# Last pair's tokens read from SBUF, combined tokens split in two steps, and three reorderings in a two-layer trunk

### What is the reference?

```python
def reference(x, positions, norm_gain, pool_w, pool_scale, ret_w_in, ...):
    for layer in range(2):
        gains = norm_gain[layer]
        h = rms_norm(x, gains[0])
        m = pool_mixer(h, ...) if layer == 0 else retention(h, ...)
        x = x + rms_norm(m, gains[1])
        h = rms_norm(x, gains[2])
        f = conv_glu(h, mlp_w_up[layer], mlp_conv_w[layer], mlp_conv_b[layer], mlp_w_down[layer])
        x = x + rms_norm(f, gains[3])
    return x

def conv_glu(h, w_up, conv_w, conv_b, w_down):      # w_up 1024 x 5632, w_down 2816 x 1024
    u = h @ w_up
    c = conv_b + sum(shift(u, 2 - tap) * conv_w[tap] for tap in range(3))
    gate, val = split(c, 2)
    return (silu(gate) * val) @ w_down
```

### Which lines change?

The last pair's operands of three steps (the last step of products 1, 6 and 7) are read from the SBUF tiles that hold them, so that their stores and loads are left out; the other late stores of that pair wait for 22 steps in place of 11, and one gain row is loaded after step 33. The combined tokens are split into high and low parts first for three of four token tiles, then for the last. In channel tile 3 the split of the next weights and the gated product move behind the sum of the second-half columns. In layer 1, the splits of the token tiles stand behind other steps, and the third head's decay is loaded behind the first four token tiles.

```diff
--- before.py
+++ after.py
@@ -65,7 +65,7 @@
 
 
 
-H_TILES = {("k", 7): (0, 1, 2, 3), ("gate", 0): (4,), ("gate", 1): (5,), ("gate", 2): (6,), ("gate", 3): (7,)}
+H_TILES = {("k", 7): (0, 1, 2), ("gate", 0): (3,), ("gate", 1): (4,), ("gate", 2): (5,), ("gate", 3): (6, 7)}
 
 SLICE_STEPS = ("k", "q", "gate", "value", "out")
 STEPS = layer_two_steps()
@@ -74,7 +74,7 @@
 BLOCK_PRODUCTS = (1, 6, 7, 5, 4, 2, 3)
 DIFFERENCE_STEPS = [5 + 3 * j // 2 for j in range(KD)]
 STEPS_DOWN = KD * len(BLOCK_PRODUCTS)
-LATE_STORES = 11
+LATE_STORES = 2 * KD
 TOKEN_SUMS_STEP = 5
 RET0 = DOWN0 + STEPS_DOWN
 SLICE_OF = {}
@@ -211,6 +211,11 @@
     return BLOCK_PRODUCTS[n // KD], n % KD
 
 
+def last_pair_kept(n):
+
+    return n in (KD - 1, 2 * KD - 1, 3 * KD - 1)
+
+
 def difference_made(n):
 
     return n in DIFFERENCE_STEPS
@@ -221,7 +226,7 @@
     if not DOWN0 <= s < RET0:
         return 1
     product, _ = down_step(s - DOWN0)
-    return 1 + (product not in (6, 7)) + 2 * difference_made(s - DOWN0)
+    return (not last_pair_kept(s - DOWN0)) + (product not in (6, 7)) + 2 * difference_made(s - DOWN0)
 
 
 def raw_level(s):
@@ -485,6 +490,8 @@
         def first_turn_bank(t):
             return 6 if t in (TH + 1, TH + 3) else 4
 
+        FIRST_TILES, LAST_TILE = slice(0, (TH - 1) * P), slice((TH - 1) * P, HALF)
+
         def turn_bank(t):
             return (0, 2, 0, 2, 4, 6, 4, 6)[t]
 
@@ -494,12 +501,26 @@
         def mix_bank(t):
             return 4 if t == 1 else 0
 
+        def tokens_of(n):
+
+            if not last_pair_kept(n):
+                return raw_of(DOWN0 + n)[:, 0:HALF]
+            return {KD - 1: conv[0][:, 0, HALF:], 2 * KD - 1: conv[1][:, 1, 0:HALF], 3 * KD - 1: conv[0][:, 1, HALF:]}[n]
+
+        def wait_last_tokens(eng, n):
+
+            if n == KD - 1:
+                eng.wait_ge(mult_done, FT - 1)
+            elif last_pair_kept(n):
+                eng.wait_ge(sums_made, sums_by(TOKEN_SUMS_STEP - 1) + 1)
+
         def resident(product, k):
 
             return (w_difference if product == 7 else w_column)[:, k, :]
 
         EVEN_STORES, ODD_STORES = 5 * 16, 3 * 16
-        ALL_EVEN, ALL_ODD = EVEN_STORES * (KD - 1) + 2 * 16, ODD_STORES * (KD - 1) + 2 * 16
+        ALL_EVEN, ALL_ODD = EVEN_STORES * (KD - 1), ODD_STORES * (KD - 1) + 2 * 16
+        ALL_SUMS = 32 * (KD - 1) + 16
         PRODUCTS = 6
         MADE1, MADE6, MADE7, MADE5, MADE4, MADE2 = range(1, PRODUCTS + 1)
         QUADS = 5
@@ -696,17 +717,20 @@
                 tokens = {1: g_scr[2 * k][:, second_half], 6: sum_scr[2][k], 7: sum_scr[3][k], 5: sum_scr[1][k],
                           4: g_scr[2 * k + 1][:, first_half], 2: g_scr[2 * k + 1][:, second_half],
                           3: sum_scr[4][k]}[product]
-                if product == 1:
-                    sp.wait_ge(g_stored[0], EVEN_STORES * k + (64 if k < KD - 1 else 16))
+                if last_pair_kept(n):
+                    pass
+                elif product == 1:
+                    sp.wait_ge(g_stored[0], EVEN_STORES * k + 64)
                 elif product == 6:
-                    sp.wait_ge(sums_stored, 32 * k + (16 if k < KD - 1 else 32))
+                    sp.wait_ge(sums_stored, 32 * k + 16)
                 elif product == 7:
-                    sp.wait_ge(g_stored[0], EVEN_STORES * (k + 1) if k < KD - 1 else ALL_EVEN)
+                    sp.wait_ge(g_stored[0], EVEN_STORES * (k + 1))
                 elif product in (5, 4, 2):
                     sp.wait_ge(g_stored[1], ODD_STORES * (k + 1) if k < KD - 1 else ALL_ODD)
                 else:
-                    sp.wait_ge(sums_stored, 32 * k + 32)
-                sp.dma_start(raw[:, first_half], tokens).then_inc(full, 16)
+                    sp.wait_ge(sums_stored, 32 * k + 32 if k < KD - 1 else ALL_SUMS)
+                if not last_pair_kept(n):
+                    sp.dma_start(raw[:, first_half], tokens).then_inc(full, 16)
                 if n == 0:
                     wait_product(sp, FT - 1, MADE7)
                 if n == 4:
@@ -790,10 +814,10 @@
                 j, half0, half1 = i // 2, slice(0, HALF), slice(HALF, SEQ)
                 src = conv[i % 2][:, 0, :]
                 pool.wait_ge(mult_done, i + 1)
+                if i == FT - 2:
+                    return
                 if i % 2 == 0:
                     pool.dma_start(g_scr[i][:, half1], src[:, half1]).then_inc(g_stored[0], 16)
-                    if i == FT - 2:
-                        return
                     pool.dma_start(sum_scr[3][j], src[:, half0]).then_inc(g_stored[0], 16)
                     pool.dma_start(sum_scr[1][j], src[:, half0]).then_inc(g_stored[0], 16)
                     pool.dma_start(sum_scr[2][j], src[:, half1]).then_inc(g_stored[0], 16)
@@ -804,9 +828,7 @@
                     even, odd = conv[0][:, 1, :], conv[1][:, 1, :]
                     pool.wait_ge(sums_made, sums_by(TOKEN_SUMS_STEP - 1) + 1)
                     pool.wait_ge(slice_done, DOWN0 + LATE_STORES)
-                    pool.dma_start(sum_scr[2][j], odd[:, half0]).then_inc(sums_stored, 16)
                     pool.dma_start(sum_scr[4][j], odd[:, half1]).then_inc(sums_stored, 16)
-                    pool.dma_start(sum_scr[3][j], even[:, half1]).then_inc(g_stored[0], 16)
                     pool.dma_start(g_scr[i], src).then_inc(g_stored[1], 16)
                     pool.dma_start(sum_scr[1][j], even[:, half0]).then_inc(g_stored[1], 16)
                     return
@@ -878,14 +900,14 @@
             pool.wait_ge(ang_stored, 32 * (SEQ // AW))
             pool.wait_ge(g_stored[0], ALL_EVEN)
             pool.wait_ge(g_stored[1], ALL_ODD)
-            pool.wait_ge(sums_stored, 32 * KD)
+            pool.wait_ge(sums_stored, ALL_SUMS)
             for q in x_stored:
                 pool.wait_ge(q, 16 * TH)
             for t in range(TH):
                 pool.wait_ge(slice_done, DOWN0 + 2 * KD + 2 * t)
                 pool.dma_start(x_st0[:, t, :], x_scr[t]).then_inc(x_in[t], 16)
+            pool.wait_ge(slice_done, DOWN0 + 3 * KD)
             pool.dma_start(gain_post[:, :], row(norm_gain[0, 3])).then_inc(gain_in, 16)
-            pool.wait_ge(slice_done, DOWN0 + 3 * KD)
             pool.dma_start(gain_pre[:, :], row(norm_gain[1, 0])).then_inc(gain_in, 16)
 
             def keep_h(t, src):
@@ -925,7 +947,7 @@
 
             load_decay(0)
             for step, j in STEPS:
-                if step == "scores" and j < HEADS - 1:
+                if step == "scores" and j < HEADS - 1 and j != 1:
                     load_decay(j + 1)
                 if (step, j) == ("k", 2 * HEADS - 1):
 
@@ -935,6 +957,7 @@
                         if t == 0:
                             pool.wait_ge(half_keyed, 1)
                         if t == TH:
+                            load_decay(2)
                             pool.wait_ge(slice_done, SLICE_OF[step, j] + 1)
                             pool.wait_ge(own_done, 1)
                         pool.dma_start(h_f[:, t, :], h_scr[t]).then_inc(x_in[t], 16)
@@ -1459,8 +1482,9 @@
                     i, which = ((FT - 1, MADE6), (FT - 2, MADE2), (FT - 1, MADE2), (FT - 1, MADE4))[n]
                     wait_product(act, i, which)
                 wait_raw(act, DOWN0 + n)
+                wait_last_tokens(act, n)
                 if product in (1, 6, 7):
-                    run(hi[:, 0:HALF], raw[:, 0:HALF], ACT.Copy)
+                    run(hi[:, 0:HALF], tokens_of(n), ACT.Copy)
                 if product in (6, 5, 4):
                     act.wait_ge(sums_made, sums_by(n))
                 elif product == 7:
@@ -1554,8 +1578,8 @@
                 act.wait_ge(conv_done, 2 * i + (1 if i < CLASSIC else 2))
                 run(conv[i % 2][:, 0, :], conv[i % 2][:, 0, :], ACT.Silu).then_inc(silu_done, 1)
 
-            def high_tokens(n):
-                run(T_HI[n][:, :, :], T_F[n][:, :, :], ACT.Copy).then_inc(t_hi_done, 1)
+            def high_tokens(n, part):
+                run(T_HI[n][:, :, part], T_F[n][:, :, part], ACT.Copy).then_inc(t_hi_done, 1)
 
             def high_sums(i):
                 act.wait_ge(w_summed, 2 * (i - CLASSIC) + 1)
@@ -1576,11 +1600,12 @@
             split_w(2 * CLASSIC)
             act.wait_ge(pool_done, TT)
             act.wait_ge(x_stored[1], 16 * TH)
+            act.wait_ge(t_sum, TH - 1)
+            for n in (T2, T3, T1, T4):
+                high_tokens(n, FIRST_TILES)
             act.wait_ge(t_sum, TH)
-            high_tokens(T2)
-            high_tokens(T3)
-            high_tokens(T1)
-            high_tokens(T4)
+            for n in (T2, T3, T1, T4):
+                high_tokens(n, LAST_TILE)
 
             for i in range(CLASSIC, FT):
                 act.wait_ge(slice_done, 2 * i)
@@ -1849,8 +1874,9 @@
                 if n + 1 < STEPS_DOWN:
                     make_sums(n + 1)
                 dve.wait_ge(ring_hi_done, n + 1)
+                wait_last_tokens(dve, n)
                 if product in (1, 6, 7):
```

(14 more changed lines are left out.)

### Where does the old version spend its time?

One profiled execution on the slowest core, in us unless ns is written; L12 is line 12 of the kernel. 1 busy time (PEld: TensorE's weight loads), 2 busy tenths in 40 slices (PEclk: granted clock), 3 DMA queues, 4 the chain that ended last, 5 costly groups with the idle time before them and its releaser, 6 DMA issues.

```text
span 1123.2 us, 15762 instructions; the slowest of 8 cores (1109.2 to 1123.2 us)
## 1 busy us (share of the span) xinstructions
PE 1093.6 (97%) x6260; PEld 955.8 (85%) x6260; DVE 761.6 (68%) x958; ACT 479.2 (43%) x716; POOL 309.5 (28%) x333
## 2 busy tenths in 40 slices
PE   8999999999999999999899999999998999999998
PEld 6898778888888888887688888898888999999996
DVE  2799888989899898877666678983444201424367
ACT  3973444444444444434443347662116211124365
POOL 1459336644456355110000003110014000301220
PEclk9999999999999999999999999999999999999999
DMA  8631265555654745457858866853319526978891
GB/s 203 231 129 39 85 154 121 151 127 150 134 144 108 172 110 161 101 126 219 245 162 234 268 206 189 257 193 113 123 51 311 176 73 221 334 257 272 297 307 75
DMA packets 70328, 197.41 MB, mean 176 GB/s; under 512 B 8235, under 2 KB 9643, under 8 KB 70254
## 3 DMA queue, kind: packets, MB, share of 16 engines
q1 hardware_dynamic: 51454, 140.52, 39.7%
q0 software_dynamic: 18800, 55.88, 19.0%
HBM read 159.93 MB, written 41.68 MB: 179 GB/s over the span
## 4 chain that ended last, share of the span: by engine, by line
PE 75%; DVE 9%; DMA 6%; POOL 4%; ACT 3%; issue 1%; SPq 0%; DVEq 0%; POOLq 0%; ACTq 0%
PE ps L979 18%; PE ps L981 18%; PE ps L980 18%; PE ps L1261 15%; DMA w_raw<-in_weights 3%; DMA w_corner<-in_weights 2%; DVE ring_lo L1856 2%; DMA h_f<-h_scratch 1%; PE ps L1038 1%; PE ps L1303 1%; DVE conv L1965 1%; PE ps L1015 1%; PE ps L1070 1%; DVE t_lo L1986 1%; POOL t_f L772 1%
## 5 line engine op out<-in xcount | busy, mean ns | idle before, releaser
L979 PE MATMUL ps<-a_hi,w_hi 128*128 128x512 f32 (+1 forms) x416 | 149.6, 360 | 0.1
L980 PE MATMUL ps<-a_lo,w_hi 128*128 128x512 f32 (+1 forms) x416 | 148.3, 356 | 0.0
L981 PE MATMUL ps<-a_hi,w_lo 128*128 128x512 f32 (+1 forms) x416 | 148.3, 356 | 0.0
L979 PE MATMUL ps<-ring_hi 128*128 128x512 f32 x308 | 122.1, 396 | 8.1 <-DVE ring_lo L1854 7.4
L980 PE MATMUL ps<-ring_lo,ring_hi 128*128 128x512 f32 x308 | 120.9, 393 | 0.0
L981 PE MATMUL ps<-ring_hi,ring_lo 128*128 128x512 f32 x308 | 120.8, 392 | 0.0
L1965 DVE SCALAR_TENSOR_TENSOR conv<-u_t,cols,conv 128x1023 f32<-128x1023 f32 x80 | 103.4, 1292 | 18.8 <-ACT conv L1546 17.2
L979 PE MATMUL ps<-t_hi,sum_hi 128*128 128x512 f32 x240 | 93.5, 389 | 0.9 <-DVE t_lo L1986 0.9
L981 PE MATMUL ps<-t_hi,sum_lo 128*128 128x512 f32 x240 | 93.4, 389 | 0.0
L980 PE MATMUL ps<-t_lo,sum_hi 128*128 128x512 f32 x240 | 93.4, 389 | 0.0
L979 PEld LDWEIGHTS ps<-a_hi,w_hi 128*128 128x128 f32 x416 | 78.6, 189 | 11.6 <-issue 0.3
(11 more groups left out here) (318 smaller groups left out, 2570.8 us busy)
## 6 DMA issues: line engine op xcount, KB each, us to landing
w_raw<-in_weights SPq DMA_DIRECT2D x94, 512.0 KB, 4.8
raw_more<-in_weights SPq DMA_DIRECT2D x48, 512.0 KB, 6.6
sum_scratch<-conv POOLq DMA_DIRECT2D x64, 256.0 KB, 4.1
w_own<-in_weights SPq DMA_DIRECT2D x32, 512.0 KB, 7.2
w_raw<-sum_scratch SPq DMA_DIRECT2D x44, 256.0 KB, 3.7
w_raw<-in_weights SPq DMA_DIRECT2D x44, 256.0 KB, 4.6
w_raw<-g_scratch SPq DMA_DIRECT2D x33, 256.0 KB, 3.7
g_scratch<-conv POOLq DMA_DIRECT2D x11, 512.0 KB, 5.6
```

The costliest lines, as they stand in the source:

```text
L979: mm(dst, lhs[0], rhs[0], start=start, stop=False, skip_group_check=more)
L980: mm(dst, lhs[0], rhs[1], start=False, stop=False, skip_group_check=more)
L981: return mm(dst, lhs[1], rhs[0], start=False, stop=stop, skip_group_check=more)
```

### How long did it take before?

| what | value |
| --- | --- |
| median of 3 runs | 1125.9 us (1125.01 to 1185.35) |
| the profiled execution | 1125.06 us |
| its span on the slowest core (core 3) | 1123.2 us |
| spans of the 8 cores | 1109.2 to 1123.2 us |
| TensorE matmul busy | 1093.6 us, 97% of the span |
| weight loads, VectorE, ScalarE, GpSimd busy | 85%, 68%, 43%, 28% |
| DMA queue of SyncE, of GpSimd (share of 16 engines) | 39.7%, 19.0% |

### Faster or slower?

Run time went down by 1.0%.

Against runs of the kernel before on the same chip, the changed kernel takes 0.9896 of the time, 95% interval [0.9853, 0.9938]; on 1125.5 us (the mean of 1125.9 and 1125.01) that is 11.7 us less.

The account below looks back on a forecast made before the run. TensorE was taken to bound the kernel, busy for 1093.6 of 1123.2 us. The terms won 12 us together, with 3 us put against them, giving 1117 us, between 1111 and 1123; chance 0.95 within 2%.

Parts of the forecast that it names:

- Only TensorE's waits can be won: Whole kernel: the change removes no matmul and no split, so it can only win back waits of TensorE.
- Dropping and postponing the late stores: First layer's block products: was to win 4.5 us of TensorE's wait for low parts and about 1.5 us of clock dip.
- the long wait: First layer's block products: TensorE waits 4.9 us at once for low parts; 4.5 us of it expected to go.
- 1.5 us of clock: First layer's block products: part of the clock's dip (0.85 over 20 us) expected to be won back.
- Three short waits ahead of these stores: First layer's block products: waits of 2.5 us that start before the last pair's late stores and were to stay.
- The gated product stood directly before a sum: Moving it from before the sum TensorE waited 2.7 us for: 2.5 us, and 1 us of the 0.95 clock.
- Splitting the combined tokens in two steps: Was to shorten TensorE's 0.9 us wait for the first low tokens by 0.5 us.
- Splitting the token tiles of layer 1 later: Was to free ScalarE for the gates, which cost 2.9 us; 2 us taken, as tiles must land before the mix.
- 3 us were put against the gain: Whole kernel: 3 us off, as TensorE reaches later loads earlier and a core with fewer of these waits may become slowest.
- the way to a slower kernel: Postponed stores push token loads into the fifth product; the long wait moves and grows, 5 us lost, 1131 us.

### Why was the prediction right in its main mechanism and wrong in its terms?

The main cause of the measured gain (ratio 0.9896, [0.9853, 0.9938], 11.7 us) is that the last pair's late stores no longer run among the loads of the weight corners. With the whole part on the block products put back, the ratio is 0.9965 [0.9947, 0.9983], so that two thirds of the gain go. With its stores alone put back, at their old step, the stretch of the block products takes 186.3 us (mean of the cores) against 181.0. The steps of the forecast, one by one:

- **Only TensorE's waits can be won.** Right: the matmuls are the same 6260, and each stretch became shorter by lost waits and by the clock that comes back with them.
- **Dropping and postponing the late stores was to win 4.5 us of the long wait and 1.5 us of clock.** Right in kind, too small in size. On the core that was slowest the stretch fell from 190.05 to 181.24 us, 8.8 us: its waits from 6.01 to 0.62 us, and 3.4 us beyond the waits. The term that was mis-sized most is the clock. The forecast read a clock of 0.85 over 20 us, which is 3.0 us by itself, and took half of it. Behind the 4.93 us wait the matmuls took 0.43 us in place of 0.23 for over 5 us; from that wait on, 72 matmuls took 18.9 us in place of 16.3, 2.6 us more. The other 0.8 us beyond the waits are not traced. That core had the longest stretch before; on the mean of the cores it fell by 4.8 us. In the chain of waits of the kernel before (start, length, what):

```profile
560.71 0.79 PE ps L979
561.50 0.43 PE ps L980
...
565.34 0.43 PE ps L980
565.77 0.37 PE ps L981
566.14 0.23 PE ps L979
```

- **What in this part does it.** The forecast took dropping and postponing together. With the remaining 1.0 MB of late stores back at step 11, the stretch takes 182.8 us. That is 1.8 us more than in the changed kernel and 1.0 us more than in the slowest other kernel with these stores at step 22. With 1.5 MB there, it takes 186.3 us, so most of the cost comes with the last 0.5 MB. The GpSimd queue's stores slowed the SyncE queue's loads: the slowest 256 KB corner of each core near 550 us landed after 4.8 us (mean of the cores) without these stores, 6.6 us beside 1.0 MB of them and 8.6 us beside 1.5 MB. The Trainium skill, "DMA: Bandwidth & Descriptors", in "Queues, rings and completion order", says that a DMA engine takes the queues that have work in turn, packet by packet; by that rule a burst on one queue slows the loads on another, and these landing times agree. That the cost in time grows faster than this delay would fit loads that run ahead far enough to hide the first of it; their lead itself was not measured. Nor was a kernel run with all 1.5 MB after 22 steps, so whether postponing alone is enough stays open.
- **Three short waits ahead of these stores, 2.5 us, stay.** Right on that core: 0.52, 1.32 and 0.62 us, before and after. For the third this is chance: it is 0 to 1.9 us by core before, and 0 to 1.2 us after.
- **The gated product stood directly before a sum that TensorE waited 2.7 us for; moving it was to win 2.5 us and 1 us of clock.** Wrong in the wait: the move is worth 1.4 us, from the kernel with the gated product and the weight split put back alone (433.1 against 431.7 us), and only 0.5 us of that are waits. The step read the wait as the price of the operations in front of the sum. They are 2.3 us (the weight split and the two operations of the gated product). But with them gone VectorE waits 1.05 us, on every core, for ScalarE's high part of another weight block, for which it didn't wait before. So the wait at channel tile 3 falls from 2.7 to 1.5 us only, and one of 0.5 to 1.3 us appears at tile 4. VectorE's low part of that weight block, before:

```profile
152.83 0.69 DVE L2063 TENSOR_TENSOR w_lo<-w_raw,w_hi 128x512 fp32r<-128x512 f32 x1
```

after:

```profile
150.97 0.69 DVE L2092 TENSOR_TENSOR w_lo<-w_raw,w_hi 128x512 fp32r<-128x512 f32 x1 [1.05 <-ACT w_hi L1630]
```

- **Splitting the combined tokens in two steps was to win 0.5 us.** Too small: 1.6 us, and both the 0.9 and the 0.5 us wait go. VectorE starts its low parts 3.2 us earlier and ends them 1.9 us earlier, though it makes eight operations in place of four. Its timeline, the first of the low tokens and the operation behind them, before:

```profile
122.08 8.90 DVE L1986 TENSOR_TENSOR t_lo<-t_f,t_hi 128x2048 fp32r<-128x2048 f32 x4 [3.21 <-ACT t_hi L1558]
130.90 0.69 DVE L2052 TENSOR_TENSOR sum_lo<-sum_f,sum_hi 128x512 fp32r<-128x512 f32 x1
```

after:

```profile
118.85 2.85 DVE L2012 TENSOR_TENSOR t_lo<-t_f,t_hi 128x1536 fp32r<-128x1536 f32 x1
...
129.03 0.68 DVE L2081 TENSOR_TENSOR sum_lo<-sum_f,sum_hi 128x512 fp32r<-128x512 f32 x1
```

- **Splitting the token tiles of layer 1 later was to win 2 us.** Wrong: 1.0 us on the core that was slowest, 0.25 us on the mean. The step took one core's wait for the whole effect. Before, the gates waited 1.1 to 3.9 us by core, as the token tiles landed; now it is 2.0 us on every core, and cores whose tiles had come early lost by it. Before, ScalarE waited for these tiles, as here on the core that was slowest:

```profile
ACT h_hi L1723 <- DMA h_f<-h_scratch: 3.3, 3, 2.6
```

Now it stands 2.5 us for the third head's scores, which VectorE scales behind two token tiles.

- **3 us were put against the gain, as another core may become the slowest.** On the core that was slowest the three stretches gave 13.2 us, against 12 forecast; 2.0 us of it were lost because another core became the slowest. That core had won less, as the forecast has it (6.0 us in the three stretches). But it became the slowest by chance, as it began 3.5 us later than in the profile before (87.94 against 84.46 us), ahead of all that the change touches. No wait came behind the postponed stores up to the short wait near 700 us, on any core, so the way to a slower kernel was not taken.

The forecast gain of 8.9 us was thus too small against 11.7 us. The late stores gave 2.8 us more on that core than the forecast, and the gated product gave 2.1 us less; the smaller terms miss by about 1 us each, with both signs, so that it is luck that the sum came as near as it did. The range of 1111 to 1123 us holds the 1113.7 us of the runs in the ratio, not the median of all four, 1125.06 us: it was reckoned from waits alone, and put the spread between executions of one kernel at nothing, though the kernel before had taken 1125.01 to 1185.35 us.

### What carries over to other kernels?

Stores that nobody waits for still delay the loads that the next engine needs: count what is in flight when they start, and drop or postpone enough of them. Here 1.0 MB of them cost 1 to 2 us and 1.5 MB cost about 5 us. A wait of TensorE for VectorE is not priced by the operations just before it: when they go, VectorE may meet the next thing that is late, here 1.05 us for ScalarE. A wait that differs from core to core should be priced on the mean core as well as on the slowest, which has the longest waits partly by chance.

### What did the runs show of the hardware?

The same wait doesn't always cost the same clock. With the gated product and the weight split put back alone, all cores wait 2.65 to 2.68 us for a matmul that starts at 150 to 154 us, but the granted clock differs: it fell on seven cores and stayed on core 2. Windows of cores 2 and 6 (length; busy PE, PEld, DVE, ACT, POOL; clock; DMA share, GB/s):

```profile
core 2: us, PE busy (x) PEld busy (x) DVE busy (x) ACT busy (x) POOL busy (x), PEclk, DMA share, GB/s
...
150.00:155.00 5.00, 2.33 (x11) 1.62 (x10) 5.00 (x9) 1.08 (x2) 1.42 (x2) 1.00 0.52 89
155.00:160.00 5.00, 5.00 (x24) 4.14 (x23) 4.69 (x6) 3.34 (x4) 1.23 (x2) 1.00 0.92 201
...
core 6: us, PE busy (x) PEld busy (x) DVE busy (x) ACT busy (x) POOL busy (x), PEclk, DMA share, GB/s
...
150.00:155.00 5.00, 2.93 (x7) 2.38 (x8) 4.93 (x9) 0.52 (x1) 0.90 (x2) 0.64 0.86 182
155.00:160.00 5.00, 5.00 (x16) 3.91 (x16) 2.36 (x4) 2.19 (x3) 3.32 (x6) 0.67 0.53 160
```

Core 2 stays at the full clock, core 6 falls to half of it for a part of both windows, with 16 matmuls in 5 us in place of 24; its up-projection takes 434.5 us against 431.5 on core 2. After waits of 1.5 us, as in the changed kernel, no core's clock fell there.

VectorE's subtraction of a token tile takes 1.23 us, but 2.63 us while GpSimd subtracts the next one. The changed kernel's timeline of GpSimd and VectorE, core 3:

```profile
839.14 2.45 POOL L967 TENSOR_TENSOR h_lo<-h_f,h_hi 128x1024 fp32r<-128x1024 f32 x1 [0.61 <-ACT h_hi L1748]
...
838.14 1.23 DVE L2304 TENSOR_TENSOR h_lo<-h_f,h_hi 128x1024 fp32r<-128x1024 f32 x1 [11.53 <-ACT h_hi L1748]
840.03 2.63 DVE L2304 TENSOR_TENSOR h_lo<-h_f,h_hi 128x1024 fp32r<-128x1024 f32 x1 [0.67 <-ACT h_hi L1748]
```

It ends 1.07 us after GpSimd's, nearly the length of one undisturbed operation. On all eight cores each of VectorE's three subtractions that began beside one of GpSimd's ends 1.08 or 1.09 us after it, while the first, under way when GpSimd's began, takes 1.22 or 1.23 us. The Trainium skill, "SBUF — State Buffer", in "Who interferes with whom", says that a VectorE instruction with two inputs in SBUF contends with a GpSimd instruction that reads SBUF; these rows agree. The 1.4 us are part of the 2.5 us that ScalarE, and with it the gates, stands for the scores.
